# The first two weight slots move into two spare buffers, the first expert group moves inside the loop, and the last scatters move

## The chip, the cores and the metric

The kernel runs on one core of one Trainium2 chip. The metric is the device time in microseconds (us) of one execution; a kernel's time is the median of several runs. Engine names are those of the profile: PE is TensorE (PEld is its weight loads), DVE is VectorE, ACT is ScalarE, POOL is GpSimd, SP is SyncE, whose queue (SPq) issues all weight loads.

## The reference, cut to what matters

One encoder layer on 256 tokens of width 1024, in float32. First comes a mixer (input projection, a state-space branch, an attention branch, an output projection into the residual stream), here "the front". Then comes a mixture of 32 experts, in which every token goes to 4 of them:

```python
h2 = rms_norm(x, g_ffn)                     # 256 x 1024
top_vals, top_idx = top_k(h2 @ w_router + b_router, 4)
gates = softmax(top_vals)
# per expert e, for its tokens xb:
gu  = xb @ w_gate_up[e] + b_gate_up[e]      # 1024 -> 2048
act = clamped_swiglu(gu)                    # -> 1024
ys  = act @ w_down[e] + b_down[e]           # 1024 -> 1024
x   = x + sum over a token's experts of gate * ys
```

The expert weights are 32 x 12 MB = 384 MB of the 448 MB that the kernel reads. Each is used once.

## The kernel before

**Slots.** Weights come in slots of 1 MB (128 partitions x 2048 floats). The front has 39 slots (`NF`), loaded in turn into the `RAW` = 6 places of `raw`. The experts' slots are numbered n = 0, 1, 2, ...: 0 to 3 (`HALF`) are the first half of gate_up of expert 0, and from then on 12 (`EJ`) belong to a turn. In all 384 are loaded. A turn i of a group G (four experts, `GE`) uses 4 slots of gate_up's second half (j = 0 to 3), two of down (4, 5), four of the next expert's gate_up first half (6 to 9), and two of down (10, 11). The last turn of all leaves out j = 6 to 9.

**The ring.** Experts' slots live in a ring of 16 places (`RING`): 6 in `raw` and 10 in `raw_more`, which lies where the front's large arena was, so parts of it come free only as the front ends. Two more places, `head` (`HEAD` = 2), are used once each and never filled again. Before the change `head` holds slots 16 and 17 (`in_head`, L401); slots 0 to 15 fill the ring, and slot 18 goes to the place of slot 0. Each slot that PE has used counts `w_free` up by one; the count starts at 16 (`RING`).

**SP's order.** Near the front's end SP issues expert slots between the last front slots, each group behind a wait on a product of the front (L475 to L494): 0, 1, 4; 5 to 9; 2, 3; 13, 14; then, when `wo2` is done, 15, 10 and (after `mT3`) 16; when `wo4` is done, 11, 12 and 17. From slot 18 on (L495 to L497) each load waits for its place:

```python
for n in range(RING + HEAD, HALF + GE * EJ):
    sp_.wait_ge(w_free, n - HEAD + 1 if n < 2 * RING + HEAD else n + 1)
    load_slot(0, n, True)
```

So slot 18 is issued when slot 0 has been used, slot 19 when slot 1 has, up to slot 33; from 34 on slot n waits for slot n - 16.

**PE.** After the router PE gathers the tokens of the first group (`gather`, L1750) and runs slots 0 to 3 (`first_half_slot`) between the gathers. Then it runs the four turns of group 0 as straight code (L1881), and after them three nested levels of loop and `If` (L1883 to L1887) around the turns of the later groups; the very last turn has a code of its own (`last=True`). A turn is: transpose the gates (`turn_gates`, L1808), slots j = 0 to 3 with a transpose of the sums (L1801), `scatter(0)` of the previous expert (L1815), slots 4 and 5, `scatter(1)`, slots 6 to 9, slots 10 and 11. A scatter multiplies the gates with `ysb`, the previous expert's output, which ACT copied from PSUM (`outputs_out`, L853); it needs the transposed gates that ACT copied to `giveT` (L909). DVE adds the two halves of each scatter to `resid` (`add_scattered`, L1309). DVE and ACT have had group 0 inside their loops all along.

**The end.** After the loops PE waits for `ysb`, scatters the last expert's output into four banks, DVE adds the four, and SP stores each when it is added.

Of the kernel before, what the change touches and what calls it, by code (L numbers as in the profile page):

```python
# [19 lines left out]
ALU = mybir.AluOpType  # L20
# [3 lines left out]
P = 128  # L24
# [34 lines left out]
CAP = 64  # L59
# [60 lines left out]
def build(nc, x, xT_in, w_front, w_router, w_gate_up, w_down,  # L120
# [3 lines left out]
    with ExitStack() as ctx:  # L124
# [244 lines left out]
        y_out = sem("y_out")  # L369
        sc_filled = sem("sc_filled")  # L370
        y_added = sem("y_added")
        pick_ready = sem("pick_ready")
# [27 lines left out]

        def in_head(n, first):  # L401

            return first and RING <= n < RING + HEAD

        def use(n, first):

            return n if first and n < RING else n - HEAD

        def place(n, first=False):

            return (use(n, first) + RAW) % RING

        def ring_slot(n, first=False):

            if in_head(n, first):
                return head[:, n - RING, :]
            r = place(n, first)
            return raw[:, r, :] if r < RAW else raw_more[:, r - RAW, :]

# [4 lines left out]
        def _(sp_):  # L424
# [6 lines left out]

            def load_slot(e, n, first=False):

                i, j = (n - HALF) // EJ, (n - HALF) % EJ
                if n < HALF:
                    src = w_gate_up[e, n]
                elif i == GE - 1 and j in range(6, 10):
                    src = w_gate_up[next_of(e), j - 6]
                elif j < 4:
                    src = w_gate_up[e + i, HALF + j]  # L440
                elif 6 <= j < 10:
                    src = w_gate_up[e + i + 1, j - 6]
                else:
                    src = w_down[e + i, j - 4 if j < 6 else j - 8]
                done = head_in[n - RING] if in_head(n, first) else raw_in[place(n, first)]
                sp_.dma_start(ring_slot(n, first), src).then_inc(done, 16)  # L446

# [28 lines left out]
            sp_.wait_ge(filled, INDEX["O5"] + 1)  # L476
            for n in (0, 1, 4):
                load_slot(0, n, True)
            for n in (NF - 4, NF - 3):
                front_load(n)  # L480
            for n in range(5, RING - RAW):
                load_slot(0, n, True)
            for n in (NF - 2, NF - 1):
                front_load(n)
            sp_.wait_ge(filled, INDEX["mlaout3"] + 1)
            for n in (2, 3):
                load_slot(0, n, True)
            for m in range(NF - RAW, NF):
                sp_.wait_ge(filled, INDEX[FRONT_SLOTS[m][5]] + 1)
                load_slot(0, RING - RAW + m % RAW, True)  # L490
                if m == NF - RAW + 3:
                    sp_.wait_ge(filled, INDEX["mT3"] + 1)
                    load_slot(0, RING, True)
            load_slot(0, RING + 1, True)  # L494
            for n in range(RING + HEAD, HALF + GE * EJ):  # L495
                sp_.wait_ge(w_free, n - HEAD + 1 if n < 2 * RING + HEAD else n + 1)
                load_slot(0, n, True)  # L497
            sp_.wait_ge(routed, 1)
# [435 lines left out]
        def _(dve):  # L934
# [368 lines left out]

            def add_scattered(before, p, bank_=None):

                t, s = p // 2, p % 2
                cols = slice(512 * s, 512 * s + 512)
                dve.wait_ge(sc_filled, before + 1)
                dve.tensor_tensor(resid[:, t, cols], psc[s] if bank_ is None else bank_, resid[:, t, cols],  # L1309
                                  ALU.add).then_inc(y_added, 1)  # L1310

# [30 lines left out]
            def turn(G, i, g, last=False):  # L1342

                E = G * GE + i
                if i == 0:
                    dve.wait_ge(x_filled, G * KD + KD)
                    localise(G * GE + GE, g * GE + GE)
                    dve.wait_ge(posl_done, G + 2)
                    pick_tokens()
                if not last:  # L1350
                    dve.wait_ge(g_filled, E + 2)
                    give_gates(i)
                glu_begin(G, i, 0, g)
                glu_end(G, i, 0)
                for p in (0, 1) if last else range(4):
                    add_scattered(E * 2 + p // 2, p)
                glu_begin(G, i, 1, g)
                glu_end(G, i, 1)
                if last:
                    for p in (2, 3):  # L1360
                        add_scattered(E * 2 + p // 2, p)

# [10 lines left out]
            for p in range(4):  # L1373
                add_scattered(runs * 2 + p // 2, p, (pgu if p < 2 else psc)[p % 2])


        @block.tensor
        def _(pe):
# [375 lines left out]
            def slot_landed(G, n):  # L1754

                first = isinstance(G, int)
                if in_head(n, first):
                    pe.wait_ge(head_in[n - RING], 16)
                else:
                    r = place(n, first)  # L1760
                    before = sum(1 for m in range(NF) if m % RAW == r)
                    pe.wait_ge(raw_in[r], G * (GE * EJ // RING * 16) + 16 * (before + use(n, first) // RING + 1))

# [8 lines left out]
            def first_half_slot(G, i, j):  # L1772

                n = nth(i, j)
                slot_landed(G, n)
                for k in (2 * (j - 6), 2 * (j - 6) + 1):
                    if i in (-1, GE - 1):
                        pe.wait_ge(x_out, (G + (i > 0)) * KD + k + 1)
                    ins = gate_up_chunk((i + 1) % GE, ring_slot(n, isinstance(G, int)), k, 0)
                ins.then_inc(w_free, 1)  # L1780

            def down_slot(G, i, j, last=False):
                n = nth(i, j, last)
                slot_landed(G, n)
                w = ring_slot(n, isinstance(G, int))
# [24 lines left out]

            def scatter(t, of, to=psc):

                for s in range(2):
                    rows = slice(CAP * s, CAP * s + CAP)
                    ins = pe.matmul(to[s], giveT[rows, of, P * t:P * t + P], ysb[rows, :], start=True, stop=True)  # L1815
                ins.then_inc(sc_filled, 1)

            keep_busy(2)
# [21 lines left out]
            def turn(G, i, last=False):  # L1840

                E = G * GE + i
                turn_gates(E, i)
                for j in range(4):
                    n = nth(i, j)
                    slot_landed(G, n)
                    w = ring_slot(n, isinstance(G, int))
                    gate_up_chunk(i, w, 2 * j, 1)
# [11 lines left out]

                pe.wait_ge(y_out, E + 1)
                pe.wait_ge(g_out, E + 2)
                pe.wait_ge(y_added, 4 * E + 4)
                scatter(0, (i - 1) % GE)
                if last:
# [3 lines left out]
                down_slot(G, i, 5)  # L1869
                pe.wait_ge(y_added, 4 * E + 6)  # L1870
                scatter(1, (i - 1) % GE)
                if not last:
                    first_half_slot(G, i, 6)
                    turn_sums(G, i, 1)
                    for j in (7, 8, 9):
                        first_half_slot(G, i, j)
# [3 lines left out]

            for i in range(GE):  # L1881
                turn(0, i)
            with pe.Fori(0, PASSES) as b:  # L1883
                with pe.If(runs > b * EXPERTS):
                    with pe.Fori(0, NG) as g:
                        G = b * NG + g + 1
                        with pe.If(runs > G * GE):  # L1887
                            for i in range(GE - 1):
                                turn(G, i)
                            with pe.If(runs > G * GE + GE):  # L1890
                                turn(G, GE - 1)
                            with pe.Else():
                                turn(G, GE - 1, last=True)

            pe.wait_ge(y_out, runs + 1)
            pe.wait_ge(y_added, runs * 4 + 4)
            scatter(0, GE - 1, pgu)
            scatter(1, GE - 1, psc)

# [60 lines left out]
```

## Time and profile before

| | |
|---|---|
| median of 3 runs (lowest to highest) | 1240.41 us (1240.21 to 1240.93) |
| the profiled execution's own time | 1240.64 us |
| its span | 1238.9 us |
| granted TensorE clock | 0.999 of full speed |
| PE busy | 1180.0 us (95%) |
| DVE, ACT, POOL busy | 375.0 us (30%), 231.4 us (19%), 66.1 us (5%) |
| DMA | 448.08 MB, mean 362 GB/s |

The span is the profiled part of an execution; 1.7 us of that execution's time lie outside it. Ends of matmuls are modelled, so PE's busy share overstates its work. What matters is the time at which each slot arrives and the time at which PE is done with it.

### The profile page before, as it was taken

To read this page: it belongs to the slowest core of one execution; us is meant where nothing else is said; L and a number is where in the kernel's file an instruction comes from. 1 tells how busy PE (TensorE), PEld (TensorE's weight loads), DVE (VectorE), ACT (ScalarE), POOL (GpSimd) and SP (SyncE) were. 2 spreads that over 40 slices of the span, in tenths; PEclk is the share of its full clock that TensorE was granted. 3 is DMA by queue.
4 is the path that set the end of the run, shared out by engine and by line. 5 is a ranking of instruction groups with operands and counts; after the bars stand their busy time and mean duration, and the time that the engine had idled before them with its cause. 6 is when DMAs were issued, how large, how long until landed. Compare 5 with 4: busy or idle time off the path is not lost.

```text
span 1238.9 us, 14238 instructions
## 1 busy us (share of the span) xinstructions
PE 1180.0 (95%) x5073; PEld 467.9 (38%) x5073; DVE 375.0 (30%) x800; ACT 231.4 (19%) x475; POOL 66.1 (5%) x63
## 2 busy tenths in 40 slices
PE   8999999999999999999999899899999999999987
PEld 5675555645433333333232223223322332232222
DVE  1469522311533222232222223222322232222222
ACT  2334142102401211211021012101200211021101
POOL 1156400001100000000000000000000000000000
PEclk9999999999999999999999999999999999999999
DMA  8644313295899999999999999999999999999996
GB/s 317 247 154 161 136 68 136 88 388 228 303 425 427 426 426 427 427 427 427 427 427 427 427 428 428 427 428 427 427 427 428 427 427 427 427 428 427 427 427 278
DMA packets 65567, 448.08 MB, mean 362 GB/s; under 512 B 8864, under 2 KB 9280, under 8 KB 12416
## 3 DMA queue, kind: packets, MB, share of 16 engines
q1 hardware_dynamic: 62496, 444.69, 86.2%
q10 hardware_dynamic: 3040, 2.98, 0.7%
q8 instruction: 18, 0.29, 0.1%
q14 instruction: 13, 0.11, 0.0%
HBM read 446.58 MB, written 1.06 MB: 361 GB/s over the span
## 4 chain that ended last, share of the span: by engine, by line
PE 49%; SPq 32%; DMA 16%; issue 2%; DVE 0%; ACT 0%; DVEq 0%
SPq L446 32%; PE bank L1408 15%; PE bank L1768 14%; DMA raw_more<-in_w_gate_up 11%; PE bank L1792 6%; DMA raw<-in_w_gate_up 4%; PE bank L1439 3%; PE bank L1679 2%; PE bank L1815 2%; PE bank L1750 2%; PE bank L1801 1%; DMA raw<-in_w_front 1%; PE bank L1524 1%; PE bank L1593 0%; PE bank L1618 0%
## 5 line engine op out<-in xcount | busy, mean ns | idle before, releaser
L1768 PE MATMUL bank<-raw_more,x_ 128*64 128x512 f32 x1296 | 309.6, 603 | 15.4 <-DMA raw_more<-in_w_gate_up 14.2
L1408 PE MATMUL bank<-raw,arena 128*128 128x512 f32 (+2 forms) x452 | 188.6, 575 | 3.1 <-DMA raw<-in_w_front 3.0
L1768 PE MATMUL bank<-raw,x_ 128*64 128x512 f32 x736 | 172.8, 601 | 13.1 <-DMA raw<-in_w_gate_up 11.5
L1792 PE MATMUL bank<-raw_more,mid 128*64 128x512 f32 x624 | 146.5, 599 | 12.5 <-DMA raw_more<-in_w_down 12.1
L1768 PEld LDWEIGHTS bank<-raw_more,x_ 128*64 128x64 f32 x1296 | 80.2, 136 | 184.2 <-issue 116.6
L1309 DVE TENSOR_TENSOR resid<-bank,resid 128x512 f32<-128x512 f32 x132 | 84.9, 686 | 207.6 <-PE bank L1815 207.6
L1408 PEld LDWEIGHTS bank<-raw,arena 128*128 128x128 f32 x452 | 84.9, 190 | 99.2 <-issue 88.0
L1327 DVE TENSOR_TENSOR gu<-bank,bgu 128x512 f32<-128x512 f32 x64 | 44.2, 691 | 198.0 <-PE bank L1801 198.0
L848 ACT ACTIVATE sg<-gu 128x256 f32<-128x256 f32 x64 | 26.6, 415 | 394.3 <-DVE gu L1330 394.3
L1792 PE MATMUL bank<-raw,mid 128*64 128x512 f32 x400 | 93.6, 600 | 5.4 <-DMA raw<-in_w_down 5.1
L1300 DVE TENSOR_SCALAR give<-slot_no,posl,gatel 128x128 f32<-128x128 f32 x70 | 20.9, 343 | 234.9 <-PE bank L1808 231.5
L1768 PEld LDWEIGHTS bank<-raw,x_ 128*64 128x64 f32 x736 | 46.9, 136 | 116.3 <-issue 75.8
L1792 PEld LDWEIGHTS bank<-raw_more,mid 128*64 128x64 f32 x624 | 41.5, 136 | 113.5 <-issue 88.2
L844 ACT ACTIVATE mid<-bank 128x512 f32<-128x512 f32 x64 | 38.2, 596 | 208.3 <-PE bank L1768 168.9
L1815 PE MATMUL bank<-ysb,giveT 64*128 64x512 f32 x264 | 74.2, 640 | 1.7 <-issue 1.7
L1792 PEld LDWEIGHTS bank<-raw,mid 128*64 128x64 f32 x400 | 26.2, 136 | 69.6 <-issue 57.3
L1801 PEld LDWEIGHTS bank<-ident,mid 128*128 128x128 f32 x256 | 27.1, 140 | 46.2 <-issue 45.4
L837 ACT ACTIVATE x_<-bank,gffn 128x256 f32<-128x256 f32 x64 | 30.4, 474 | 67.8 <-PE bank L1750 67.8
L1439 PE MATMUL bank<-arena,raw 128*128 128x256 f32 x192 | 41.8, 379 | 0.0
L1801 PE MATMUL bank<-ident,mid 128*128 128x128 f32 x256 | 41.6, 285 | 0.0
L1815 PEld LDWEIGHTS bank<-ysb,giveT 64*128 64x128 f32 x264 | 20.0, 184 | 50.2 <-issue 49.3
L1439 PEld LDWEIGHTS bank<-arena,raw 128*128 128x128 f32 x192 | 36.5, 190 | 5.5 <-issue 0.5
(277 smaller groups left out, 729.3 us busy)
## 6 DMA issues: line engine op xcount, KB each, us to landing
raw_more<-in_w_gate_up SPq DMA_DIRECT2D x162, 1024.0 KB, 26.3
raw<-in_w_gate_up SPq DMA_DIRECT2D x92, 1024.0 KB, 25.8
raw_more<-in_w_down SPq DMA_DIRECT2D x78, 1024.0 KB, 26.3
raw<-in_w_down SPq DMA_DIRECT2D x49, 1024.0 KB, 26.0
raw<-in_w_front SPq DMA_DIRECT2D x32, 1024.0 KB, 6.6
raw<-in_w_front SPq DMA_DIRECT2D x3, 768.0 KB, 5.4
arena<-sums_dram ACTq DMA_DIRECT2D x4, 512.0 KB, 7.7
head<-in_w_gate_up SPq DMA_DIRECT2D x2, 1024.0 KB, 8.8
```

The costliest lines, as they stand in the source:

```text
L446: sp_.dma_start(ring_slot(n, first), src).then_inc(done, 16)
L837: act.activation(xT[:, k, :, :].rearrange("p i s -> p (i s)"), px[k % 2][:, 0:GE * CAP], ACT.Copy, scale=gffn[:, k:k + 1]).then_inc(x_out, 1)
L844: act.activation(gusb[:, hf, :], pgu[hf], ACT.Copy).then_inc(gu_out, 1)
L848: act.activation(sg[:, :, :], gu[:, :, 0, :], ACT.Sigmoid, scale=ALPHA).then_inc(sig_done, 1)
L1309: dve.tensor_tensor(resid[:, t, cols], psc[s] if bank_ is None else bank_, resid[:, t, cols], ALU.add).then_inc(y_added, 1)
L1327: dve.tensor_tensor(gu[:, :, :, :].rearrange("p c a s -> p (c a) s"), pst.rearrange("p (c s) -> p c s", c=8), bias, ALU.add).then_inc(t_re ...
L1408: ins = pe.matmul(o[:, 0:width], src[:, k, P * t:P * t + P], front_slot(s)[:, kk, c0:c0 + width], start=(k == 0), stop=(k == total - 1))
L1439: ins = pe.matmul(o[:, TOKENS * c:TOKENS * c + TOKENS], front_slot(sl)[:, k % 4, cc:cc + P], hT[:, k, :], start=(k == 0), stop=(k == KD - 1))
L1768: ins = pe.matmul(pgu[hf][CAP * part:CAP * part + CAP, :], xT[:, k, i, :], w[:, a:a + 512], start=(k == 0), stop=(k == KD - 1))
L1792: ins = pe.matmul(psy[CAP * s:CAP * s + CAP, :], actT[:, k, :], w[:, a:a + 512], start=(k == 0), stop=(k == KD - 1))
L1801: ins = pe.transpose(pst[:, P * c:P * c + P], gusb[:, hf, P * c:P * c + P], ident[:, :])
L1815: ins = pe.matmul(to[s], giveT[rows, of, P * t:P * t + P], ysb[rows, :], start=True, stop=True)
```

## The change

- `head` holds slots 0 and 1 instead of 16 and 17. Slots 2 to 17 fill the ring in the order in which 0 to 15 did: a slot's number is two higher at each place, up to slot 17. Slot 18 goes to the place of slot 2 and waits until slot 2 has been used (`w_free` at 19 instead of 17); all later slots lie where they lay. In SP's order slot 0 stands where 16 stood, and slot 1 is the first of those behind `wo4`.
- PE's straight copy of group 0 is gone; its loops run from G = 0, with one `If` fewer at the top.
- In the last turn `scatter` of the first half stands ahead of the slots j = 0 to 3, and that of the second half where the first stood; DVE adds the first half at the head of its turn.
- The last expert's scatter (`last_scatter`) stands inside the branch of the last turn, ahead of the ends of the loops, and counts a semaphore of its own (`sc_last`) at each matmul.

The diff, cut to its core:

```diff
-        def in_head(n, first):
-            return first and RING <= n < RING + HEAD
-        def use(n, first):
-            return n if first and n < RING else n - HEAD
-        def place(n, first=False):
-            return (use(n, first) + RAW) % RING
+        def ring_slot(n):
+            if n < HEAD:
+                return head[:, n, :]
...
+        def place(n):
+            return (n - HEAD + RAW) % RING
...
-            for n in (0, 1, 4):
-                load_slot(0, n, True)
+            for n in (2, 3, 6):
+                load_slot(0, n)
             for n in (NF - 4, NF - 3):
                 front_load(n)
-            for n in range(5, RING - RAW):
-                load_slot(0, n, True)
+            for n in range(7, RING - RAW + HEAD):
+                load_slot(0, n)
...
-            for n in (2, 3):
-                load_slot(0, n, True)
+            for n in (4, 5):
+                load_slot(0, n)
             for m in range(NF - RAW, NF):
                 sp_.wait_ge(filled, INDEX[FRONT_SLOTS[m][5]] + 1)
-                load_slot(0, RING - RAW + m % RAW, True)
+                if m == NF - 2:
+                    load_slot(0, 1)
+                load_slot(0, RING - RAW + HEAD + m % RAW)
                 if m == NF - RAW + 3:
                     sp_.wait_ge(filled, INDEX["mT3"] + 1)
-                    load_slot(0, RING, True)
-            load_slot(0, RING + 1, True)
+                    load_slot(0, 0)
             for n in range(RING + HEAD, HALF + GE * EJ):
-                sp_.wait_ge(w_free, n - HEAD + 1 if n < 2 * RING + HEAD else n + 1)
-                load_slot(0, n, True)
+                sp_.wait_ge(w_free, n + 1)
+                load_slot(0, n)
...
+                if last:
+                    for p in (0, 1):
+                        add_scattered(E * 2, p)
                 glu_begin(G, i, 0, g)
                 glu_end(G, i, 0)
-                for p in (0, 1) if last else range(4):
-                    add_scattered(E * 2 + p // 2, p)
+                if not last:
+                    for p in range(4):
+                        add_scattered(E * 2 + p // 2, p)
...
             for p in range(4):
-                add_scattered(runs * 2 + p // 2, p, (pgu if p < 2 else psc)[p % 2])
+                t, s = p // 2, p % 2
+                cols = slice(512 * s, 512 * s + 512)
+                dve.wait_ge(sc_last, p + 1)
+                dve.tensor_tensor(resid[:, t, cols], (pgu, psc)[t][s], resid[:, t, cols], ALU.add).then_inc(y_added, 1)
...
+            def scatter_before(E, i, t):
+                if t == 0:
+                    pe.wait_ge(y_out, E + 1)
+                    pe.wait_ge(g_out, E + 2)
+                pe.wait_ge(y_added, 4 * E + 4 + 2 * t)
+                scatter(t, (i - 1) % GE)
+
+            def last_scatter(E):
+                pe.wait_ge(y_out, E + 1)
+                for t in range(TT):
+                    if t == 1:
+                        pe.wait_ge(y_added, 4 * E + 4)
+                    for s in range(2):
+                        rows = slice(CAP * s, CAP * s + CAP)
+                        pe.matmul((pgu, psc)[t][s], giveT[rows, GE - 1, P * t:P * t + P], ysb[rows, :],
+                                  start=True, stop=True).then_inc(sc_last, 1)
...
                 turn_gates(E, i)
+                if last:
+                    scatter_before(E, i, 0)
                 for j in range(4):
...
-                pe.wait_ge(y_out, E + 1)
-                pe.wait_ge(g_out, E + 2)
-                pe.wait_ge(y_added, 4 * E + 4)
-                scatter(0, (i - 1) % GE)
+                scatter_before(E, i, 1 if last else 0)
                 if last:
                     turn_sums(G, i, 1)
                 pe.wait_ge(act_ready, G * (2 * GE) + 2 * i + 1)
                 down_slot(G, i, 4)
                 down_slot(G, i, 5)
-                pe.wait_ge(y_added, 4 * E + 6)
-                scatter(1, (i - 1) % GE)
                 if not last:
+                    scatter_before(E, i, 1)
                     first_half_slot(G, i, 6)
...
-            for i in range(GE):
-                turn(0, i)
             with pe.Fori(0, PASSES) as b:
                 with pe.If(runs > b * EXPERTS):
                     with pe.Fori(0, NG) as g:
-                        G = b * NG + g + 1
-                        with pe.If(runs > G * GE):
-                            for i in range(GE - 1):
-                                turn(G, i)
-                            with pe.If(runs > G * GE + GE):
-                                turn(G, GE - 1)
-                            with pe.Else():
-                                turn(G, GE - 1, last=True)
-
-            pe.wait_ge(y_out, runs + 1)
-            pe.wait_ge(y_added, runs * 4 + 4)
-            scatter(0, GE - 1, pgu)
-            scatter(1, GE - 1, psc)
+                        G = b * NG + g
+                        for i in range(GE - 1):
+                            turn(G, i)
+                        with pe.If(runs > G * GE + GE):
+                            turn(G, GE - 1)
+                        with pe.Else():
+                            turn(G, GE - 1, last=True)
+                            last_scatter(G * GE + GE)
```

## Rows read from the trace of the kernel before

**Rows 1.** Page, part 2: GB/s in 40 equal slices of the span.

```profile
GB/s 317 247 154 161 136 68 136 88 388 228 303 425 427 426 426 427 427 427 427 427 427 427 427 428 428 427 428 427 427 427 428 427 427 427 427 428 427 427 427 278
```

**Rows 2.** Windows: busy us by engine, clock, DMA share, GB/s.

```profile
332.00:334.00 2.00, 2.00 (x10) 0.65 (x12) 1.59 (x6) 1.97 (x5) 0.00 (x0) 1.00 0.63 180
```

**Rows 3.** PE's waits, 331 to 600, then 600 to 1200: total, times, longest.

```profile
PE bank L1768 <- DMA raw<-in_w_gate_up: 1.0, 2, 0.5
...
PE bank L1768 <- DMA raw_more<-in_w_gate_up: 11.3, 25, 0.5
```

**Rows 4.** Page, part 6: issues of `head`, KB each, median us to landing.

```profile
head<-in_w_gate_up SPq DMA_DIRECT2D x2, 1024.0 KB, 8.8
```

**Rows 5.** Timeline of SP's queue, 300 to 340: start, us, what.

```profile
302.25 0.43 SPq L446 DMA_DIRECT2D head<-in_w_gate_up  x1
311.40 0.80 SPq L446 DMA_DIRECT2D raw<-in_w_gate_up  x2
...
322.00 3.34 SPq L446 DMA_DIRECT2D raw_more<-in_w_gate_up  x2
328.02 3.92 SPq L446 DMA_DIRECT2D raw_more<-in_w_down  x2
333.86 6.22 SPq L446 DMA_DIRECT2D raw_more<-in_w_gate_up  x4
```

**Rows 6.** Source L446, the issue at 331.6, then the landing of 333.9's.

```profile
L446 SPq DMA_DIRECT2D raw_more<-in_w_down x1: 327/327/327, 331.6 to 331.6; - x1
...
DMA to landing us min/median/max: 5.3/5.3/5.3
...
DMA to landing us min/median/max: 5.8/5.8/5.8
```

**Rows 7.** Chain that ended last, 230 to 420: start, us, what.

```profile
320.09 1.87 PE bank L1768 x8
...
326.11 1.87 PE bank L1768 x8
```

**Rows 8.** Timelines of PE, ACT and DVE around the loops' beginnings.

```profile
331.51 0.44 PE L1808 MATMUL bank<-ident,give 128*128 128x128 f32 x2
...
436.30 0.44 PE L1808 MATMUL bank<-ident,give 128*128 128x128 f32 x2
...
331.00 1.28 ACT L844 ACT_TABLE_LOAD   x1 [0.87 <-issue]
...
332.00 0.17 DVE L1287 COPY posl<-pos 128x8 f32 x1 [1.65 <-issue]
```

**Rows 9.** Timelines of ACT and PE, the last turn's first slots.

```profile
1210.47 0.38 ACT L909 ACTIVATE giveT<-bank 128x256 f32<-128x256 f32 x1
...
1211.14 1.94 PE L1768 MATMUL bank<-raw_more,x_ 128*64 128x512 f32 x8 [0.84 <-DMA raw_more<-in_w_gate_up]
1213.57 1.94 PE L1768 MATMUL bank<-raw_more,x_ 128*64 128x512 f32 x8 [0.49 <-DMA raw_more<-in_w_gate_up]
...
1216.73 1.94 PE L1768 MATMUL bank<-raw_more,x_ 128*64 128x512 f32 x8 [0.63 <-DMA raw_more<-in_w_gate_up]
```

**Rows 10.** Chain that ended last, 1190 to the end.

```profile
1189.70 29.41 DMA raw_more<-in_w_gate_up
...
1221.09 1.06 PE bank L1815 x4
...
1231.01 0.61 ACT ysb L853
1231.62 1.03 issue
```

**Rows 11.** Source L520 (second half of the last slot, issued 1203.4): landing.

```profile
DMA to landing us min/median/max: 25.4/25.4/25.4
```

**Rows 12.** Windows, columns as in rows 2.

```profile
1226.00:1227.00 1.00, 1.00 (x6) 0.30 (x4) 0.00 (x0) 0.40 (x1) 0.00 (x0) 1.00 0.14 57
```

**Rows 13.** Page, part 3: instruction fetches of one queue: packets, MB, share.

```profile
q8 instruction: 18, 0.29, 0.1%
```

More of the change, by code:

```diff
@@ L370, in build @@
         sc_filled = sem("sc_filled")
+        sc_last = sem("sc_last")
         y_added = sem("y_added")
@@ L399, in nth @@
             return HALF + EJ * i + j - (HALF if last else 0) if i >= 0 else j - 6
-        def in_head(n, first):
-            return first and RING <= n < RING + HEAD
-        def use(n, first):
-            return n if first and n < RING else n - HEAD
-        def place(n, first=False):
-            return (use(n, first) + RAW) % RING
[L413 to L417, printed above, removed]
+        def ring_slot(n):
+            if n < HEAD:
+                return head[:, n, :]
+            r = place(n)
             return raw[:, r, :] if r < RAW else raw_more[:, r - RAW, :]
+        def place(n):
+            return (n - HEAD + RAW) % RING
         block = ctx.enter_context(nc.Block())
@@ L430, in front_load, with load_slot @@
                 sp_.dma_start(raw[:, n % RAW, 0:kk * cols], w_front[n, :, 0:kk * cols]).then_inc(raw_in[n % RAW], 16)
-            def load_slot(e, n, first=False):
+            def load_slot(e, n):
                 i, j = (n - HALF) // EJ, (n - HALF) % EJ
@@ L444, in load_slot @@
                     src = w_down[e + i, j - 4 if j < 6 else j - 8]
-                done = head_in[n - RING] if in_head(n, first) else raw_in[place(n, first)]
-                sp_.dma_start(ring_slot(n, first), src).then_inc(done, 16)
+                done = head_in[n] if n < HEAD else raw_in[place(n)]
+                sp_.dma_start(ring_slot(n), src).then_inc(done, 16)
             def next_of(e):
@@ L1302, in give_gates, with add_scattered @@
                 ins.then_inc(give_ready, 1)
-            def add_scattered(before, p, bank_=None):
+            def add_scattered(before, p):
                 t, s = p // 2, p % 2
@@ L1308, in add_scattered @@
                 dve.wait_ge(sc_filled, before + 1)
-                dve.tensor_tensor(resid[:, t, cols], psc[s] if bank_ is None else bank_, resid[:, t, cols],
-                                  ALU.add).then_inc(y_added, 1)
+                dve.tensor_tensor(resid[:, t, cols], psc[s], resid[:, t, cols], ALU.add).then_inc(y_added, 1)
             localise(0, 0)
@@ L1360, in turn @@
                     for p in (2, 3):
-                        add_scattered(E * 2 + p // 2, p)
+                        add_scattered(E * 2 + 1, p)
             with dve.Fori(0, PASSES) as b:
@@ L1754, in slot_landed @@
             def slot_landed(G, n):
-                first = isinstance(G, int)
-                if in_head(n, first):
-                    pe.wait_ge(head_in[n - RING], 16)
+                if n < HEAD:
+                    pe.wait_ge(head_in[n], 16)
                 else:
-                    r = place(n, first)
+                    r = place(n)
                     before = sum(1 for m in range(NF) if m % RAW == r)
-                    pe.wait_ge(raw_in[r], G * (GE * EJ // RING * 16) + 16 * (before + use(n, first) // RING + 1))
+                    pe.wait_ge(raw_in[r], G * (GE * EJ // RING * 16) + 16 * (before + (n - HEAD) // RING + 1))
             def gate_up_chunk(i, w, k, hf):
@@ L1778, in first_half_slot @@
                         pe.wait_ge(x_out, (G + (i > 0)) * KD + k + 1)
-                    ins = gate_up_chunk((i + 1) % GE, ring_slot(n, isinstance(G, int)), k, 0)
+                    ins = gate_up_chunk((i + 1) % GE, ring_slot(n), k, 0)
                 ins.then_inc(w_free, 1)
@@ L1784, in down_slot @@
                 slot_landed(G, n)
-                w = ring_slot(n, isinstance(G, int))
+                w = ring_slot(n)
                 for k2 in range(2):
@@ L1809, in turn_gates, with scatter @@
                 ins.then_inc(g_filled, 1)
-            def scatter(t, of, to=psc):
+            def scatter(t, of):
                 for s in range(2):
                     rows = slice(CAP * s, CAP * s + CAP)
-                    ins = pe.matmul(to[s], giveT[rows, of, P * t:P * t + P], ysb[rows, :], start=True, stop=True)
+                    ins = pe.matmul(psc[s], giveT[rows, of, P * t:P * t + P], ysb[rows, :], start=True, stop=True)
                 ins.then_inc(sc_filled, 1)
+            def scatter_before(E, i, t):
[13 more added lines that the diff above has]
+                                  start=True, stop=True).then_inc(sc_last, 1)
             keep_busy(2)
@@ L1846, in turn @@
                     slot_landed(G, n)
-                    w = ring_slot(n, isinstance(G, int))
+                    w = ring_slot(n)
                     gate_up_chunk(i, w, 2 * j, 1)
```

## The prediction

> **What bounds the kernel now.** I read the page's slices of DMA rate first, then PE's waits, then SP's queue and the chain of waits at the beginning and the end of the experts. A slice is 31 us; from the twelfth on, that is from 341 us, all but the last stand at 425 to 428 GB/s [rows 1]. That is a stream without gaps: 1.0486 MB at 427.5 GB/s is 2.45 us a slot, and the reader should keep that number. PE does not set this pace. Until 600 us it waits for a slot twice, 1.0 us in all, because it works off the slots that were loaded ahead; after 600 it waits for nearly every slot [rows 3]. PE is faster than the stream, its lead runs out halfway, and from then on a slot is used when it lands. So the end is set by three things: when the stream begins to run without gaps, how many slots are then left, and what PE, ACT, DVE and SP do after the last slots land. PE's work in between is hidden.
>
> The beginning of the stream is the delicate place. The last loads that need no free place go out at 311.4 to 312.3. The next, slot 18, waits for slot 0 to be used: its matmuls run from 320.09 for 1.87 us, and SP issues at 322.00 [rows 5, 7]. One 3 us pause follows another: the issues stand at 322.0, 325.0, 328.0, 331.6 and 333.9, that is, slots 18 to 22 [rows 5]. Two issues stand in the row of 322.00 and two in that of 328.02, and as one takes 0.33 us [rows 6], the second begins that long before the row's end. These are more than 2.45 us apart up to the fourth, so the DMA engines idle between them (180 GB/s in 332 to 334 [rows 2]); from 341 us on they don't [rows 1]. A transfer lost here is never made up, as the stream has no slack later.
>
> **The slots in `head`: the price.** Before, 18 slots are ahead of PE and slot 18 follows slot 0. After, slot 18 goes to slot 2's place and waits for slot 2, whose matmuls run from 326.11 for 1.87 us: issue at 328.02 and not at 322.00 [rows 5, 7]. Slot 19 takes the issue at 331.6, slot 20 that at 333.9, and so on. The times of the issues are PE's and stay; the first two, at 322.0 and 325.0, are gone, and each later one carries a slot with a number two lower. Was the DMA free at 331.6 in the kernel before, so that nothing of the earlier two was left to be worked off? Yes: that load landed in 5.3 us, the next in 5.8 [rows 6], against 2.45 us of transfer, and 328.0 + 2.45 lies ahead of 331.6. So from the issue at 331.6 on the new stream is the old one with the numbers shifted by two, and the last slot lands 2 x 2.45 = 4.9 us later. In the old kernel the wait also grew by two slots, but at slot 34, when the stream had loads queued; there it cost nothing. Bounds: 4.4 (if the thin queue of 333.9 to 340 closes up half a microsecond better) and 5.3 (if the same pauses cost a little more). I take 4.9, as the issue times leave little else.
>
> **Slots 0 and 1 come late. Do they make PE wait?** No. Slot 0 takes the issue at 302.25, and the two loads of `head` landed 8.8 us after theirs [rows 4, 5]: 311.1, needed at 320.1. Slot 1 is now the first of those issued at 311.40; with some 5 us [rows 6] it lands near 316.5, and even as the third of its batch, at 312.3 + 8.8 = 321.1, it would be ahead of its use near 323.1 (slot 0's use and the 3.0 us that lie between their issues). Cost nothing; the cover left is 9 us for slot 0 and 6.6 for slot 1.
>
> **Group 0 inside PE's loop.** PE's sequencer must now load the number of runs, set up two loops and pass one branch before the first transposes of the gates, which start at 331.51 before. ACT and DVE do the same in the kernel before: from the end of their last work to their first instruction in the loop took 0.87 and 1.65 us, loading that number included [rows 8]. PE already loads it, behind `giveT`, while slot 3's matmuls run. Later PE enters these loops at 436.30 directly behind its matmuls [rows 8], as its sequencer runs ahead. By ACT's and DVE's figures PE is ready 0 to 0.5 us late. Late next is slot 4 and with it the load issued at 333.9; that load landed 0.5 us later than the one before it took [rows 6], so part is absorbed. I take +0.2 us, bounds 0 and 0.5. The turns themselves pass behind loads already queued.
>
> **The first scatter of the last turn.** It takes 1.06 us on the chain behind the last gate_up slot, which was issued at 1189.70 and landed 29.41 us later, at 1219.11; from there PE has no pause up to the last down slot [rows 10]. Moved ahead of j = 0, it has to wait for `giveT`, copied from 1210.47 for 0.38 us, so it ends near 1211.9, while slot j = 0 began at 1211.14. That is 0.8 us late; PE idled 0.49 us ahead of slot j = 1 and 0.63 us ahead of j = 2 [rows 9], 1.1 in all, so by j = 2 the delay is gone. DVE's two adds, moved ahead of its first GLU, lie in the time in which DVE waits for those slots. Gain at most 1.06. Does the last slot land early enough? Its second half was issued at 1203.4 and took 25.4 us [rows 11]: 1228.8; behind it PE has two of eight pairs, 0.9 us, so PE cannot end before 1229.7. It ended at 1231.0, so 1.06 fits, with a small wait at slot j = 10. I take -0.85, bounds -1.06 and -0.2 (delay at the turn's head not absorbed).
>
> **The last scatter ahead of the loops' ends.** `ysb` is ready at 1231.62, and then 1.03 us pass as "issue" before the scatter [rows 10]: PE is still leaving its loops. With the scatter in the branch its weight load can follow at once. The exit then runs behind the scatter, hidden by DVE's four adds and the stores. DVE and ACT leave their loops before they are needed. A count at each matmul could let DVE start 0.4 us sooner, or could cost as much if the two halves no longer overlap. I take -1.0, bounds -1.4 and -0.6.
>
> **The sum.** 4.9 + 0.2 - 0.85 - 1.0 = +3.25 us on an execution of 1240.64 us: 1243.9. That execution lay 0.2 us above the median, so I forecast 1243.7 us. The bounds add up to 4.4 + 0 - 1.06 - 1.4 = +1.9 and 5.3 + 0.5 - 0.2 - 0.6 = +5.0: 1242.3 to 1245.4, the forecast's own range. A change within 0.2% (2.5 us, 1237.9 to 1242.9) can't be told from none.
>
> **Rivals.** *The delay is absorbed (not slower).* One mechanism: somewhere before 1219 us the DMA stands idle for want of a free place, so that the late start is caught up. Then only the ends count: 1240.4 + 0.2 - 1.85 = 1238.8 us. It decides only if the idle time is 2.5 us or more after 340 us. Against it stand 28 slices at full rate [rows 1]; for it, that a slice is 31 us and 1% of a slice is 0.3 us, so idle moments could hide in the rounding. Chance 0.08.
>
> *Fewer instruction fetches.* PE's straight group is gone, and with it about five of the 18 blocks fetched on this queue [rows 13]. A block goes over the same DMA engines as the weights, and a slot is complete when the last of its 16 shares is. At 1226 to 1227 us the rate is 57 GB/s, though the last half slot lands at 1228.8 [rows 11, 12]: most engines have finished and a few trail by up to 2.9 us. If the fetches made that trail, fewer of them give back part; half of it, 1.5 us, makes 1242.2 us. Against it: they are 0.1% of the DMA time, and those of other engines stay. Chance 0.15.
>
> *A fetch stalls PE at its loop.* The branch into the loops, and from the end of group 0 back to its head, now comes with the weight stream running. If the code must be fetched first, at the price of a lone load from issue to landing, 5.3 us [rows 6], ahead of slot 4, the issues from 333.9 on slip by that: 1243.7 + 5.1 = 1248.8 us. Against it: PE passed into the loops at 436.30 with no pause, and the stream was full then. Chance 0.04. The Trainium skill speaks for this rival ("Runtime: NRT & Kernel Launch", section "Instruction fetch mechanics"): a taken branch to code outside the pages held forces a fetch before execution goes on, which is why full unrolling is preferred. By that rule the rolled form would be the dearer one wherever the loop's body isn't held; by the row at 436.30 it is held or prefetched, and the sum goes by the row.
>
> **How the numbers follow.** Forecast 0.70, of which 0.62 above 1242.9. Absorbed 0.08 (0.06 same, 0.02 faster). Fewer fetches 0.15 (0.12 same, 0.03 slower). Stall 0.04, slower. The last 0.03 is for a gain I don't see. Faster 0.05, same 0.26, slower 0.69. The range runs from 1241.5, which takes in most of the fetch rival, to 1245.5; outside are the stall, the absorbed delay and about 0.05 of the rest.
>
> **What the profile after would show.** Right: in SP's queue the first weight load behind 312.3 stands at 328.0, with the next at 331.6; no load of a slot is issued at 322 or 325; the `head` loads land before 320 us; PE's first L1808 transposes lie at 331.5 to 332.0; the last gate_up slot lands near 1224; behind it one scatter and not two ahead of the last down matmul; the "issue" ahead of the last scatter is under 0.1 us. Wrong: the last gate_up slot lands before 1222 (delay absorbed or fetches saved), or PE shows pauses of microseconds at the loop's head or at a group's end, or a matmul group in the last turn waits for DVE.

## The result, and the profile after

The changed kernel takes 1243.36 us (12 runs, 1242.84 to 1244.05) against 1240.38 us (12 runs, 1239.48 to 1240.94): +2.98 us, ratio 1.0024 with a 95% interval of 1.0015 to 1.0032. The forecast was 1243.7 us, with a range of 1241.5 to 1245.5. The profiled execution's span is 1241.9 us, 3.0 more than before.

The page of the kernel after, part 2 (GB/s in 40 slices) and the fetch queue of part 3. They answer to [rows 1] and [rows 13]; the eleventh slice (310 to 341 us) is down from 303 to 241 GB/s, the full slices after it are as before, and the fetches are 15 instead of 18:

```profile
GB/s 322 249 155 151 136 68 136 103 372 237 241 427 427 425 426 429 427 427 427 429 427 427 428 428 427 427 428 428 427 427 428 428 427 427 428 427 427 427 428 295
...
q8 instruction: 15, 0.25, 0.1%
```

SP's queue after, in two windows (answers to [rows 5]): the loads at 322.0 and 325.0 are gone, and the first refill stands where the third stood. Then one window (columns as in [rows 2]): from 320 to 324 us nothing is moved:

```profile
327.60 3.93 SPq L439 DMA_DIRECT2D raw_more<-in_w_gate_up  x2
333.60 2.04 SPq L439 DMA_DIRECT2D raw_more<-in_w_down  x2
```

```profile
320.00:324.00 4.00, 4.00 (x24) 1.78 (x20) 3.56 (x15) 1.12 (x3) 0.00 (x0) 1.00 0.00 0
```

The chain that ended last, 310 to 345 us after (answers to [rows 7], and at 331.15 to [rows 8]). The front ended 0.4 us sooner in this execution; slots 0 and 1, now in `head`, start as planned, so their late loads cost nothing. The "issue" of 0.11 us is PE's way into its loops:

```profile
319.66 1.87 PE bank L1767 x8
...
325.69 1.87 PE bank L1767 x8
...
329.29 1.87 PE bank L1767 x8
331.15 0.11 issue
331.26 0.43 PE bank L1807 x2
```

PE's timeline in the last turn after (answers to [rows 9] and the head of [rows 10]; the bracket is idle time and what ended it). The first scatter (L1814 at 1215.92) waits 0.83 us for `giveT`, two slots then run without a pause, and by 1221.54 PE is waiting for DMA again: absorbed. Behind the last gate_up slot (1223.97) one scatter is left:

```profile
1215.92 1.13 PE L1814 MATMUL bank<-ysb,giveT 64*128 64x512 f32 x4 [0.83 <-ACT giveT L903]
1216.98 3.65 PE L1767 MATMUL bank<-raw_more,x_ 128*64 128x512 f32 x16
1220.56 0.66 PE L1800 MATMUL bank<-ident,mid 128*128 128x128 f32 x4
1221.54 1.94 PE L1767 MATMUL bank<-raw_more,x_ 128*64 128x512 f32 x8 [0.33 <-DMA raw_more<-in_w_gate_up]
1223.97 1.94 PE L1767 MATMUL bank<-raw_more,x_ 128*64 128x512 f32 x8 [0.49 <-DMA raw_more<-in_w_gate_up]
1225.84 1.13 PE L1814 MATMUL bank<-ysb,giveT 64*128 64x512 f32 x4
...
1227.49 3.65 PE L1791 MATMUL bank<-raw,mid 128*64 128x512 f32 x16
1231.36 3.65 PE L1791 MATMUL bank<-raw,mid 128*64 128x512 f32 x16 [0.22 <-DMA raw<-in_w_down]
```

And the chain at the end after. The 1.03 us of "issue" ahead of the scatter is 0.04:

```profile
1231.36 3.67 PE bank L1791 x16
1235.03 0.02 issue
1235.05 0.61 ACT ysb L847
1235.66 0.04 issue
1235.70 1.18 PE bank L1833 x4
```

The same chain before had these two lines for the last gate_up slot and the last scatter:

```profile
1219.15 1.94 PE bank L1768 x8
...
1232.65 1.15 PE bank L1815 x4
```

So the 3.0 us of the two spans come apart like this: the last gate_up slot begins at 1223.97 instead of 1219.15 (+4.82), the last down matmul ends at 1235.03 instead of 1230.99 (+4.04, so 0.78 back), and the last scatter begins at 1235.70 instead of 1232.65 (+3.05, so 0.99 back). The last half slot landed at 1208.2 + 25.5 = 1233.7 us, against 1228.8 before: 4.9 us later, two transfers.

### The profile page after: what moved, and what is told of

It is laid out like the page before. It is cut to its first block, busy times and chain, and to the rows that moved or that the text cites. A ratio compares the mean times of both kernels' runs of the same rounds, so it can differ in the third digit from the quotient of the medians.

```text
span 1241.9 us, 14259 instructions
## 1 busy us (share of the span) xinstructions
PE 1182.2 (95%) x5073; PEld 467.3 (38%) x5073; DVE 375.3 (30%) x800; ACT 231.3 (19%) x475; POOL 66.1 (5%) x63
## 3 DMA queue, kind: packets, MB, share of 16 engines
q10 hardware_dynamic: 3040, 2.98, 0.7%
## 4 chain that ended last, share of the span: by engine, by line
PE 55%; DMA 29%; SPq 14%; issue 1%; DVE 0%; ACT 0%; DVEq 0%
DMA raw_more<-in_w_gate_up 24%; PE bank L1767 16%; PE bank L1408 15%; SPq L439 14%; PE bank L1791 8%; PE bank L1439 3%; PE bank L1814 3%; PE bank L1750 2%; PE bank L1679 2%; DMA raw<-in_w_down 2%; DMA raw<-in_w_gate_up 2%; PE bank L1800 1%; DMA raw<-in_w_front 1%; PE bank L1524 1%; PE bank L1593 0%
## 5 line engine op out<-in xcount | busy, mean ns | idle before, releaser
L1303 DVE TENSOR_TENSOR resid<-bank,resid 128x512 f32<-128x512 f32 x128 | 82.4, 686 | 209.7 <-PE bank L1814 209.7
L1814 PE MATMUL bank<-ysb,giveT 64*128 64x512 f32 x256 | 72.3, 641 | 0.8 <-ACT giveT L903 0.8
L847 ACT ACTIVATE ysb<-bank 128x512 f32<-128x512 f32 x33 | 19.7, 596 | 97.9 <-PE bank L1791 97.9
```

The costliest lines, as they stand in the source:

```text
L1303: dve.tensor_tensor(resid[:, t, cols], psc[s], resid[:, t, cols], ALU.add).then_inc(y_added, 1)
L1814: ins = pe.matmul(psc[s], giveT[rows, of, P * t:P * t + P], ysb[rows, :], start=True, stop=True)
```

## Experiments

Each was timed in turns with the kernel before on one chip; us are differences of medians, ratios have 95% intervals.

**1. The lookahead alone.**

```diff
-                sp_.wait_ge(w_free, n - HEAD + 1 if n < 2 * RING + HEAD else n + 1)
+                sp_.wait_ge(w_free, n + 1)
```

> The kernel before with one edit: every refill n from 18 on waits until slot n - 16 has been used, as in the changed kernel; layout, straight group and ends stay. If the two slots of lookahead are the price (the stream starts at 328.0 and not at 322.0): +4.9 us, 1245.3, the last gate_up slot lands near 1224.0, and the changed kernel's own +3.0 is this less the gains at the end. If the price of the changed kernel lies in its loop or in instruction fetches: 0 to +1 us. If the stream has slack later: 0.

Measured: 1245.19 us, +4.73, ratio 1.0038 (1.0024 to 1.0051). SP's queue (window 318 to 335) shows the refills at the forecast times, and the chain has the last gate_up slot at 1223.89:

```profile
328.02 3.92 SPq L446 DMA_DIRECT2D raw_more<-in_w_gate_up  x2
333.85 0.33 SPq L446 DMA_DIRECT2D raw_more<-in_w_down  x1
```

```profile
1194.90 28.94 DMA raw_more<-in_w_gate_up
1223.84 0.04 issue
1223.89 1.94 PE bank L1768 x8
```

One line of SP's code, no other layout and no loop, gives the whole price.

**2. Half of it.** The wait is `n - HEAD + 2` for slots 18 to 33.

> The kernel before, refills 18 to 33 wait for slot n - 17 instead of n - 18. Lookahead theory: half the price, one transfer less, +2.45 us, 1242.8; first refill issued at 325.0. Slack theory: 0. A threshold instead of a price by the slot would show 0 here and 4.9 in the run with n - 16.

Measured: 1242.65 us, +2.19, ratio 1.0019 (1.0010 to 1.0028). The price goes by the slot: 2.2 and 4.7 us for one and two, against 2.45 and 4.9.

**3. The two places of `head` are worth nothing where the change put them.** `HEAD = 0` in the changed kernel, slots 0 to 15 in the ring, and the two late loads dropped:

```diff
-HEAD = 2
+HEAD = 0
...
-            for n in (2, 3, 6):
+            for n in (0, 1, 4):
...
-                if m == NF - 2:
-                    load_slot(0, 1)
```

> The changed kernel without the two places of head: slots 0 to 15 fill the ring, slot n from 16 on waits for slot n - 16. By my theory slots 16 and 17 go out at 321.6 and 324.6, when the DMA engines are idle in the changed kernel, and slot 18 at 327.6 as there: no change against the changed kernel, 1243.4 (+3.0 us against before), within 0.5. If the number of places loaded ahead is what counts (two fewer): 4.9 us more than the changed kernel, 1248.3.

Measured: 1243.62 us, +3.16, ratio 1.0025 (1.0015 to 1.0034), as the changed kernel (+2.98). What counts is which slot must be used before the first refill whose transfer keeps the stream full, and not how many lie ready: with `head` at the front of the order, the two places only bring two loads forward into time in which the DMA has room anyway (82 GB/s in 320 to 324 here, 0 in the changed kernel):

```profile
320.00:324.00 4.00, 4.00 (x24) 1.78 (x20) 3.56 (x15) 1.13 (x3) 0.00 (x0) 1.00 0.38 82
```

**4. Both ends alone,** on the kernel before, with DVE's edits as in the change:

```diff
                 turn_gates(E, i)
+                if last:
+                    scatter_before(E, i, 0)
...
                                 turn(G, GE - 1, last=True)
+                                last_scatter(G * GE + GE)
```

> The kernel before with the ends alone: first scatter of the last turn moved ahead of its slots, last scatter inside the branch. My theory: -0.85 and -1.0, together -1.85 us, 1238.5, the stream of slots unchanged (last gate_up slot lands at 1219.1). Rival: the last slots' landing sets the end, so only the branches count, -1.0: 1239.4. Rival: nothing.

Measured: 1238.62 us, -1.84, ratio 0.9984 (0.9975 to 0.9993). Together with experiment 1: 4.73 - 1.84 = +2.89, against +2.98 for the change. What is left for the loop, 0.1 us, is below what the runs can tell (each of the two intervals reaches more than 1 us to either side).

**5 and 6. Each end by itself.** First the second edit of that diff (`last_scatter` in the branch), then the first (the move) with the old end.

> The kernel before with the last scatter inside the branch of the last turn, and its own semaphore: -1.0 us, 1239.5, the issue gap of 1.03 us ahead of the scatter gone. Rival: the count at each matmul keeps the two halves from overlapping, +0.4 on top: -0.6.

Measured: 1239.25 us, -0.98, ratio 0.9993 (0.9984 to 1.0002): the size forecast, though the interval just reaches no change.

> The kernel before with only the first scatter of the last turn moved ahead of its slots: -0.85 us, 1239.6, with PE waiting a moment for slot j = 10. Rival: the wait for giveT at the turn's head isn't absorbed, -0.2 or nothing.

Measured: 1240.46 us, +0.23, ratio 1.0004 (0.9995 to 1.0013). This missed: the move gives nothing by itself (the interval, -0.6 to +1.6 us, leaves out -0.85), though its chain shows `ysb` 0.9 us sooner than in [rows 10]. The gain turned up again as "issue":

```profile
1230.12 0.61 ACT ysb L853
1230.73 1.79 issue
1232.52 1.15 PE bank L1819 x4
```

The scatter starts at 1232.52, against 1232.65 before. So this "issue" is no fixed cost behind `ysb`; it is the overhang of another chain. The trace also holds the records of PE's sequencer, which the views leave out. In the kernel before, its branches run from 1228.91, 0.1 us behind the landing of the last half slot, to 1232.55, without a pause. First comes the end of the inner loop; then come the three further passes of the outer loop (`PASSES` is 4), which these inputs leave empty, at 0.74 and 0.78 us from one to the next. Landing of the last half slot (issue plus time to landing), `ysb` and start of the scatter in six kernels with the old end:

| kernel | last half slot lands | `ysb` ready | scatter starts | from the landing |
|---|---|---|---|---|
| before | 1203.4 + 25.4 = 1228.8 | 1231.62 | 1232.65 | 3.8 |
| the move alone | 1203.3 + 25.5 = 1228.8 | 1230.73 | 1232.52 | 3.7 |
| SP leaves late (experiment 9) | 1203.5 + 25.5 = 1229.0 | 1230.79 | 1232.80 | 3.8 |
| SP without later passes (7) | 1202.8 + 24.1 = 1226.9 | 1229.54 | 1230.62 | 3.7 |
| the wait alone (1) | 1208.0 + 25.6 = 1233.6 | 1236.35 | 1237.37 | 3.8 |
| half of it (2) | 1205.3 + 25.4 = 1230.7 | 1233.51 | 1234.52 | 3.8 |

From `ysb` to the scatter it is 1.0 to 2.0 us, from the last landing always 3.7 or 3.8. So the old end starts its scatter 3.8 us behind the last landing, as long as `ysb` is ready by then, which it is in all six. Only when the branch has taken that second chain away does the move count: -0.98 becomes -1.84. By the intervals alone these two could be equal; the profiles tell them apart. From the start of the last gate_up slot to the start of the last scatter it is 13.50 us before, 13.48 with the move alone, 12.51 with the branch alone (1218.61 to 1231.12) and 11.73 with both (1219.13 to 1230.86), as in the changed kernel.

**7. Instruction fetches at the end.** SP's code for further passes over the experts (more than 64 tokens for one expert) is left out, so its last loads and its stores stand in straight code.

```diff
-            with sp_.Fori(0, PASSES) as b:
-                with sp_.If(runs > b * EXPERTS):
-                    with sp_.Fori(0, NG - 2) as g:
+            with sp_.Fori(0, NG - 2) as g:
...
-                    with sp_.If(runs > b * EXPERTS + EXPERTS):
-                        rest_of_group(G, e, range(skipped, HALF + GE * EJ))
-                        start_of_group(b * NG + NG, 0)
-                        rest_of_group(b * NG + NG, 0)
-                    with sp_.Else():
```

> The kernel before with SP's code for the later passes left out (the case of more than 64 tokens for one expert, which these inputs don't have), so SP's last loads and stores follow in straight code. In the kernel before, three instruction fetches lie between 1201 and 1215 us, and in the same stretch the last slots land later than the stream's pace. Fetch theory: each fetch holds up one of the 16 DMA engines by 0.7 us, the slots after it land that much later, and without them the end comes up to 2.1 us sooner: 1238.4. Rival: so small a transfer is hidden, 0, 1240.5.

Measured: 1238.73 us, -1.50, ratio 0.9988 (0.9979 to 0.9997); the span is 2.0 us shorter. PE's last four gate_up slots before are shown in part in [rows 9] (1211.14, 1213.57, 1216.73, with 3.2 us between the last two); here they follow at the stream's pace, and the last starts 2.1 us sooner (1217.08 against 1219.15):

```profile
1212.13 1.94 PE L1761 MATMUL bank<-raw_more,x_ 128*64 128x512 f32 x8 [0.52 <-DMA raw_more<-in_w_gate_up]
1214.62 1.94 PE L1761 MATMUL bank<-raw_more,x_ 128*64 128x512 f32 x8
1217.08 1.94 PE L1761 MATMUL bank<-raw_more,x_ 128*64 128x512 f32 x8 [0.52 <-DMA raw_more<-in_w_gate_up]
```

In the window of 1201 to 1216 us the kernel before has three fetches and this one none:

```profile
q14 instruction: 3, 0.02, 0.4%
```

So with three fetches of 8 KB fewer the last gate_up slot comes 2.1 us sooner in this pair of profiles, and the median time falls by 1.5 us. They move only 0.02 MB, but while they run one of the 16 DMA engines falls behind. The rate in 1216 to 1229 us shows it, in 40 slices of 0.33 us, before and then here. One engine's part of 427 GB/s is 26.7; before, some 2 us at 25 GB/s are left at the end, one engine alone, and here nothing:

```profile
GB/s 403 429 454 429 429 403 429 429 429 454 403 429 454 429 454 403 403 403 416 416 441 416 403 366 429 441 378 315 302 265 214 76 25 25 25 25 25 25 13 0
...
GB/s 403 429 429 429 429 429 403 429 454 429 429 403 454 429 403 429 454 429 403 429 403 429 391 366 416 441 416 340 290 252 202 88 0 0 0 0 0 0 0 0
```

The Trainium skill says what a late engine means for the slot ("DMA: Bandwidth & Descriptors", section "Why a DMA increments its semaphore by 16 and not by 1"): the engines of one DMA finish independently, and only the full 16 means that all data landed. The trace agrees: the last half slot lands at 1228.8 us, where the 25 GB/s end. The size is not explained: a packet of 8 KB takes 0.31 us on its engine, three of them 0.9, and not 2.1.

**8. The edits of 4 and 7 together.** It leaves out what 7 leaves out.

> Both ends of the change on the kernel before, and SP's code for later passes left out. If the fetch theory holds the gains add: -1.84 (measured for the ends) - 2.1 = -3.9 us, 1236.6. If not, 1238.6.

Measured: 1236.76 us, -3.47, ratio 0.9973 (0.9962 to 0.9983). The measured gains add within the error (-1.84 and -1.50); the 2.1 us that the expectation took for the fetches were too much.

**9 and 10. Can the fetches come later instead?** Here nothing is left out. SP waits in the last turn until DVE has done that turn's first GLU, and only then leaves its loops; in 10 the ends of the change are in as well, and SP's last loads stand ahead of its code for more passes (the first two lines, in 10 only).

```diff
-                    with sp_.If(runs > b * EXPERTS + EXPERTS):
+                    with sp_.If(runs < b * EXPERTS + EXPERTS + 1):
...
+                        sp_.wait_ge(leave, 1)
...
+                if last:
+                    dve.memset(stat[:, 63:64], 0.0).then_inc(leave, 1)
```

> The kernel before, complete, but SP stays in the last turn until DVE has done that turn's first GLU (a small memset counts a new semaphore), so that the two instruction fetches of SP's way out of its loops come after the gate_up slots have landed. Fetch theory: the last gate_up slot lands 1.4 us sooner (two fetches of 0.7; the one at 1202 stays), 1239.0 us. Rival (what helped in the run with SP's code left out was the shorter code, not the time of the fetches): 0, 1240.3.

Measured: 1240.56 us, +0.37, ratio 1.0003 (0.9994 to 1.0012).

> Both ends of the change on the kernel before, with SP's late way out, and SP's code for the last two loads put ahead of the code for later passes, so that it isn't jumped to. Nothing is left out. Fetch theory: all three fetches gone from ahead of the gate_up slots, -1.84 - 2.1 = -3.9 us, at most what the run with SP's code left out gave (-3.5): 1236.5. Rival: 1238.4, as the ends alone.

Measured: 1238.53 us, -1.66, ratio 0.9985 (0.9976 to 0.9994), as the ends alone.

Both missed, and the profile says how. In 9 the last gate_up slot did start 1.3 us sooner (1217.85), but two of SP's three fetches then fell at 1221.7 and 1226.3 (the packets' times in the trace), and the last half slot landed at 1229.0, no sooner than before; the old end, 3.8 us behind that landing, then hid that `ysb` was 0.8 us sooner. In 10 the three fetches fell at 1221.5, 1221.8 and 1227.0, and PE waits for the last half slot. The line of 9, then those of 10:

```profile
1217.85 1.94 PE L1772 MATMUL bank<-raw_more,x_ 128*64 128x512 f32 x8 [0.47 <-DMA raw_more<-in_w_gate_up]
```

```profile
1202.76 26.28 DMA raw<-in_w_down
1229.04 0.04 issue
1229.09 1.10 PE bank L1804 x4
```

Before, the fetches lie at 1202.3, 1209.0 and 1213.7, and the last half slot lands at 1228.8. So three placements within the stream's last 27 us give the same last landing. That is what one expects if the engine that serves the fetches has to do its whole share of the weights as well.

**11. Behind the stream.** As 10, but SP waits for the last half slot before it leaves.

```diff
-                        sp_.wait_ge(leave, 1)
+                        sp_.wait_ge(last_in, 16)
```

> As the run with both ends and SP's late way out, but SP stays until the last half slot has landed, so its fetches come behind the whole stream. If the DMA engine that serves them is the bound, its total work counts and not the moment: now the last half slot lands 2 us sooner (near 1226.9, against 1229.0), and the time is that of the run with SP's code left out, -3.5 us, 1236.7, provided that SP is out of its loops within 4 us, before the first store. If its way out takes the 7 us that it took before under load, SP is the bound at the end: 1239.5.

Measured: 1238.55 us, -1.50, ratio 0.9987 (0.9978 to 0.9996). The last half slot now took 24.1 us from its issue at 1202.45 and landed at 1226.6, and `ysb` is ready at 1228.50, 2.3 us sooner than with the ends alone. But SP's way out takes 5.4 us even then, and its first store waits for it; DVE's first add began at 1229.73:

```profile
1202.45 2.10 SPq L517 DMA_DIRECT2D raw<-in_w_down  x1
1232.00 1.82 SPq L527 DMA_DIRECT2D out_x<-resid  x4
```

The rule on taken branches that the prediction weighed for PE (the Trainium skill, "Runtime: NRT & Kernel Launch", section "Instruction fetch mechanics": code outside the pages held must be fetched before execution goes on) fits SP here: in the kernel before, one branch at the end of its outer loop stands at 1205.63 and the next record at 1210.66, 5.0 us later under the full stream, and in this run it is 2.8 us (1227.12 to 1229.97), with fetches at 1227.6 and 1228.1. PE passed into its loops with 0.11 us of pause.

**12. The stores go to ACT's queue,** all else as 11; nothing is left out.

```diff
-                    sp_.wait_ge(y_added, runs * 4 + 4 + 2 * t + s + 1)
-                    sp_.dma_start(out[P * t:P * t + P, cols], resid[:, t, cols]).then_inc(stored, 16)
+                    act.wait_ge(y_added, runs * 4 + 4 + 2 * t + s + 1)
+                    act.dma_start(out[P * t:P * t + P, cols], resid[:, t, cols]).then_inc(stored, 16)
```

> As the run in which SP stays until the last half slot has landed, but ACT issues the four stores of the result, so that SP's way out of its loops (done at 1232.0 there) isn't ahead of a store. Nothing is left out. The first store then goes out behind DVE's first add, near 1230.4: the 1.5 us that were lost there come back, -3.5 us, 1236.6. If ACT's issues are dearer than SP's (0.33 us each), up to 1 us of it is lost: 1237.6.

Measured: 1236.64 us, -3.57, ratio 0.9971 (0.9959 to 0.9982). It beats both kernels: the straight first group with its 18 slots ahead, both ends of the change, SP's fetches behind the stream, and the stores on a queue that is free. The queue by itself is no gain: from the start of the last scatter to the end of the span it is 6.2 us here (1228.50 to 1234.7) and 6.2 with SP's stores in experiment 4 (1230.86 to 1237.1); in 11 it is 7.8. ACT's timeline:

```profile
1227.85 0.60 ACT L849 ACTIVATE ysb<-bank 128x512 f32<-128x512 f32 x1 [2.69 <-PE bank L1801]
1230.38 2.13 ACTq L931 DMA_DIRECT2D out_x<-resid  x4
```

## Why the prediction held, step by step, and where it did not

- **The stream bounds, and two transfers are lost at its start: +4.9.** Right. The wait alone gave +4.73, half of it +2.19, and removing the two places gave the same time as moving them. In the profiles the last gate_up slot came 4.82 us later and the last landing 4.9. One reading beside it was loose: the load of 328.0 was still on its way at 331.6 (it took 5.1 us to land, and 330 to 332 us ran at 422 GB/s). It did no harm, as the load of 331.6 landed 3.8 us behind it, more than a transfer.
- **Slots 0 and 1 arrive in time.** Right; they landed 8.9 and 4.8 us after their issues, at 310.7 and 315.7, and PE started them at 319.66 and 3 us after.
- **The loop, +0.2.** Right in kind: 0.11 us of "issue" at its head; the difference of the runs, 0.1 us, is within their error.
- **The first scatter, -0.85, and its wait for `giveT` absorbed.** Right in this kernel (0.78 in the profile; 0.86 between experiments 5 and 4). Wrong as a term that stands by itself: alone it measured +0.23. The working priced the scatter on the chain through `ysb` and took the 1.03 us of "issue" behind it for a constant; it was the distance to a second chain, last landing + 3.8 us. The sum came out right because the change removes both at once; that is luck in so far as the prediction had not seen that the one term hangs on the other.
- **The last scatter in the branch, -1.0.** Right: -0.98, and 1.03 us down to 0.04. The feared loss of overlap by a count at each matmul did not come (1.18 us for the pair, 1.15 before).
- **Rival, fewer instruction fetches.** It did not decide: PE's fetches went from 18 to 15, not to 13, and the stream did not gain. The trail that it pointed at, from 1226 to 1228.8 us, was made by fetches, but by three of SP's, and the change removes none of those: without them the trail is gone (experiment 7). Its price of 1.5 us is what their removal measured.
- **Rival, a stall at PE's loop.** No pause of that kind: 0.11 us at the loop's head, and none at the end of group 0, where PE goes from its last down slot (432.51 for 3.60 us) straight to the next transposes at 436.05. **Rival, delay absorbed:** refuted by experiments 1 and 2.

What stays open: in the profiles the last gate_up slot lies 5.25 us later once slot 0's shift is taken out (4.82 + 0.43), 0.2 to 0.3 us more than two transfers and the loop's head. That is within what profiles of equal streams differ by: from the issue at 328.0 (or 327.6) to the start of the last gate_up slot it is 891.1 us before, 890.6 with the branch alone and 891.5 with the move alone. Also open is what a fetch costs elsewhere. From 341 to 1190 us PE has eight fetches of 16 KB before and five after, and no gain of the stream shows; and the one SP fetch that experiment 7 keeps near the end, at 1186.6, leaves no trail.

## What to carry to other kernels

When a stream of transfers bounds a kernel, count what decides the moment from which it runs without gaps: which buffer's release lets each refill go. Here the spare buffers paid at the end of the prefetched order, where they let the first refills wait for the first slots; at the front of it they paid nothing. "Issue" ahead of an instruction is not a cost to be subtracted before one knows when its engine's sequencer began on what lies between; two waits that end close together must be removed together.

## What the runs showed of the hardware that was not expected

- Three instruction fetches of together 0.02 MB held a saturated weight stream up: 1.5 us by the medians, 2.1 us between two profiles, where 0.9 us would be their time on one DMA engine. In three placements within the last 27 us of the stream the last landing was the same (1228.8 to 1229.0 us); behind the stream's end they cost it nothing (1226.6).
- The same price does not show for PE's fetches in mid-stream, three fewer of 16 KB each.
- A loop's empty passes cost time where the exit is waited for: PE's three empty outer passes and the ends around them took 3.6 us. SP's way out took 7.0 us under the weight stream and 5.4 us behind it, of which 5.0 and 2.8 us lie behind one branch.
